# Resident expert biases picked by a one-hot operand, products of the taps on VectorE, and a weighted sum in two column tiles

**Profiler page.** The page is one execution under the profiler, slowest core; times in us unless marked ns, Lnnn a source line. Parts: engine busy times, 40 slices in busy tenths (PEclk is TensorE's granted clock), DMA queues, the critical chain, the costliest instruction groups (busy, mean ns, idle before and its releaser), DMA issues.

```text
span 1515.9 us, 20835 instructions
## 1 busy us (share of the span) xinstructions
PE 1313.0 (87%) x6981; PEld 620.1 (41%) x6982; DVE 505.0 (33%) x1104; ACT 241.0 (16%) x545; POOL 63.6 (4%) x74
## 2 busy tenths in 40 slices
PE   4996899997797889677997999577979999999997
PEld 2664565564535334122433343132433443343443
DVE  1246667565515313211223113111321312211323
ACT  1122333332501011000111001000110111010111
POOL 2003110100301000000000000000000000000000
PEclk8998999999898999878999999778999999999999
DMA  8104021110170599999989999999997999999845
GB/s 290 36 26 163 9 55 31 43 51 15 39 298 1 222 387 420 421 420 418 419 328 419 420 417 420 419 421 416 422 421 292 422 399 420 420 420 418 353 180 203
DMA packets 98203, 431.79 MB, mean 285 GB/s; under 512 B 19098, under 2 KB 27605, under 8 KB 65396
## 3 DMA queue, kind: packets, MB, share of 16 engines
q1 hardware_dynamic: 96862, 429.61, 70.3%
q0 software_dynamic: 688, 1.20, 0.3%
q10 hardware_dynamic: 622, 0.59, 0.1%
HBM read 429.51 MB, written 2.23 MB: 285 GB/s over the span
## 4 chain that ended last, share of the span: by engine, by line
PE 65%; DMA 15%; SPq 8%; DVE 4%; issue 3%; ACT 2%; DVEq 2%; ACTq 1%
PE bank L513 61%; DMA arena<-in_b_gate_up_dram 10%; SPq L330 5%; DMA arena<-in_w_gate_up_dram 4%; PE bank L516 4%; SPq L334 1%; SPq L357 1%; DVE arena L1310 1%; ACT arena L1072 1%; DMA arena<-in_w_in_dram 1%; DVE m L1310 1%; DMA arena<-in_conv_w_dram 1%; DVE arena L1313 0%; DVE m L1517 0%; DVEq L1582 0%
## 5 line engine op out<-in xcount | busy, mean ns | idle before, releaser
L513 PE MATMUL bank<-arena 128*32 128x512 f32 (+9 forms) x5768 | 1157.9, 534 | 45.9 <-ACT arena L1072 23.6
L513 PEld LDWEIGHTS bank<-arena 128*64 128x64 f32 (+3 forms) x5768 | 513.0, 153 | 662.7 <-issue 573.8
L1313 DVE TENSOR_SCALAR arena<-bank 128x512 f32<-128x512 f32 (+2 forms) x92 | 62.8, 682 | 709.6 <-PE bank L513 700.4
L1072 ACT ACTIVATE arena<-bank 128x256 f32<-128x256 f32 (+3 forms) x264 | 121.6, 487 | 431.0 <-PE bank L516 228.8
L513 PE MATMUL bank<-arena,cst 1*32 1x512 f32 (+5 forms) x308 | 55.0, 746 | 95.1 <-DMA arena<-in_b_gate_up_dram 86.1
L516 PE MATMUL bank<-cst,arena 128*128 128x128 f32 (+5 forms) x663 | 102.5, 285 | 39.1 <-DMA arena<-in_conv_w_dram 11.8
L1278 ACT ACTIVATE arena<-arena 128x512 f32<-128x512 f32 x36 | 22.7, 630 | 571.5 <-DVE arena L1313 571.5
L516 PEld LDWEIGHTS bank<-cst,arena 128*128 128x128 f32 (+5 forms) x663 | 78.3, 146 | 77.0 <-issue 45.4
L1310 DVE TENSOR_TENSOR arena<-arena,bank 128x512 f32<-128x512 f32 (+1 forms) x135 | 83.8, 679 | 19.4 <-PE bank L513 18.9
L1554 DVE TENSOR_REDUCE s<-arena 128x8 f32<-128x512 f32 x64 | 43.9, 686 | 77.5 <-ACT arena L1203 75.3
L513 PEld LDWEIGHTS bank<-arena,cst 1*32 1x32 f32 (+3 forms) x308 | 10.5, 139 | 127.9 <-issue 124.4
(11 more groups left out here) (175 smaller groups left out, 277.1 us busy)
## 6 DMA issues: line engine op xcount, KB each, us to landing
arena<-in_w_gate_up_dram SPq DMA_DIRECT2D x128, 2048.0 KB, 22.4
arena<-in_w_down_dram SPq DMA_DIRECT2D x64, 2048.0 KB, 18.9
arena<-in_cache_kv_latent_dram SPq DMA_DIRECT2D x64, 128.0 KB, 2.0
arena<-in_w_in_dram SPq DMA_DIRECT2D x2, 2048.0 KB, 19.7
arena<-in_w_out_dram SPq DMA_DIRECT2D x1, 4096.0 KB, 12.8
arena<-in_w_in_dram SPq DMA_DIRECT2D x2, 1344.0 KB, 11.5
arena<-in_w_uq_dram SPq DMA_DIRECT2D x1, 1152.0 KB, 6.9
arena<-in_x_prompt_dram SPq DMA_DIRECT2D x1, 1024.0 KB, 7.2
```

Source lines behind the costliest of these rows:

```text
L513: return pe.matmul(out, lhsT, rhs, start=a, stop=b)
L1072: return act.activation(out, in_, ACT.Copy)
L1313: return dve.tensor_scalar(out, a, s1, s2, op0, op1) if s2 is not None else dve.tensor_scalar(out, a, s1, None, op0)
```

**Old kernel.**

| | us |
|---|---|
| median of 3 runs | 1517.18 (1517.03 to 1518.53) |
| the profiled execution | 1517.81 |
| its span | 1515.9 |
| TensorE busy with matmuls | 1313.0 (87%) |
| VectorE busy | 505.0 (33%) |
| ScalarE busy | 241.0 (16%) |
| GpSimd busy | 63.6 (4%) |

**Reference program.**

```python
# convolution of the sampled rows: a window of 31 rows for each token, one tap set per channel
y = conv(buf, conv_w) + conv_b                       # buf: 30 state rows + 8 new rows per sequence

# attention of one sampled sequence over 8 cached pages of 128 rows and its own 8 rows
s = einsum('...qhd,...khd->...hqk', q, k) * ATTN_SCALE
p = softmax(s)                                       # 8 heads x 8 queries = 64 rows
o = einsum('...hqk,...khd->...qhd', p, v)

# experts: 320 tokens, the top 4 of 32 experts each
gu = xb @ w_gate_up[e] + b_gate_up[e]                # (1024) @ (1024 x 2048) + (2048)
gate = minimum(gu[:, :1024], 7.0)
up = clip(gu[:, 1024:], -7.0, 7.0)
h = (up + 1.0) * gate * sigmoid(1.702 * gate)
y = h @ w_down[e] + b_down[e]                        # (1024) @ (1024 x 1024)
```

**Patch.**

- The gate/up biases of all 32 experts are loaded once, by two transfers from GpSimd's queue before the experts: gates in partitions 0 to 31, ups in 32 to 63. The stationary operand of the bias matmul is no longer a row of ones but `mine`: ones in the row of the item's expert and zeros elsewhere. VectorE builds it with two operations per pair of items in `take_tokens`, from a table `owner` that routing fills.
- `bias_row`, and the waits that went with it, are gone.
- The products of windows and taps go from GpSimd to VectorE, at page 4 of the sequence that reduces them.
- The weighted sum alternates between the column halves of TensorE by the page's parity, so bank 7 holds two partial sums in partitions 0 to 63 and 64 to 127. Both are copied, and matmuls with `fold` (two identities on top of each other) transpose and add them. The sum of the probabilities is spread by one such matmul more, and the division comes after it.

```diff
@@ sync engine
-            def bias_row(e):
-                src = b_gate_up[0, bass.ds(e[0], 1), :]
-                sp.dma_start(bias[0:1, :], src[:, 0:DE]).then_inc(S("bias_in"), 16)
-                sp.dma_start(bias[32:33, :], src[:, DE:2 * DE]).then_inc(S("bias_in"), 16)
...
-            sp.wait_ge(S("moe_zero"), 2)
-            bias_row((0, 0))
...
-                sp.wait_ge(S("bias_used"), begin)
-                bias_row(e)
@@ gpsimd
-            def tap_products(c):
-                pool.tensor_tensor(s_prod.rearrange("p (s q) j -> p s q j", s=DEC_B), windows(c),
-                                   cw[:, 0:W * CC].rearrange("p (j c) -> p c j", c=CC)[:, bass.ds(c, 1), :].unsqueeze(1)
-                                   .broadcast_to([128, DEC_B, DEC_T, W]), ALU.mult).then_inc(S("s_prod"), 1)
-            tap_products(0)
...
-                pool.wait_ge(S("s_sum"), i + 1)
-                tap_products(i + 1)
...
-            pool.memset(bias, 0.0).then_inc(S("moe_zero"), 1)
+            for part in range(2):
+                pool.dma_start(bias[32 * part:32 * part + NE, :], b_gate_up[0, :, DE * part:DE * part + DE]).then_inc(S("bias_in"), 16)
+            pool.engine_nop().then_inc(S("moe_zero"), 1)
@@ tensor
                 for b in range(PAGES):
-                    mm(PS[7][0:64, 0:260], s_all[t][:, b, :], ck[t][:, b, ONE:CROW], b == 0, False)
+                    p = 64 * (b % 2)
+                    mm(PS[7][p:p + 64, 0:260], s_all[t][:, b, :], ck[t][:, b, ONE:CROW], b < 2, b == PAGES - 1)
                 mm(PS[7][0:64, 0:260], pn[:], ckv[:, 2, ONE:CROW], False, True).then_inc(S("ck_used"), 1)
...
                 pe.wait_ge(S("oc_n"), n + 1)
+                mm(PS[6][:, 384:448], den, fold[:], True, True)
                 for l in range(2):
-                    last = tr(PS[6][:, 256 + 128 * l:384 + 128 * l], ocn[:, 128 * l:128 * l + 128])
+                    last = mm(PS[6][:, 256 + 64 * l:320 + 64 * l], ocn[:, 4 + 128 * l:132 + 128 * l], fold[:], True, True)
...
-                pe.wait_ge(S("bias_in"), 32 * e + 32)
...
-                        last = mm(outs_[q], ones[row:row + 1, 0:m],
-                                  bias[row:row + 1, 512 * (q % 2):512 * (q % 2) + 512], True, False)
-                    last.then_inc(S("bias_used"), 1)
+                        mm(outs_[q], mine[row:row + NE, t, 0:m],
+                           bias[row:row + NE, 512 * (q % 2):512 * (q % 2) + 512], True, False)
...
+            pe.wait_ge(S("bias_in"), 32)
@@ vector
+            tt(fold[:], ident[:, 0:64], ident[:, 64:128], ALU.add)
...
-            def normalise(n):
+            def take_halves(n):
                 dve.wait_ge(S("ck_used"), n + 1)
-                dve.reciprocal(rden[0:64, 0:1], PS[7][0:64, 0:1])
-                dve.drain()
-                ts(ocn[0:64], PS[7][0:64, 4:260], rden[0:64, 0:1]).then_inc(S("oc_n"), 1)
+                dve.tensor_copy(ocn, PS[7][:, 0:260])
+                ts(den, ones, PS[7][:, 0:1])
+                dve.drain()
+                dve.engine_nop().then_inc(S("oc_n"), 1)
...
                 dve.wait_ge(S("oc_T"), n + 1)
+                dve.reciprocal(rden[:], PS[6][:, 384:448])
+                dve.drain()
...
-                dve.tensor_copy(dst, PS[6][:, 256:512].rearrange("p (l x) -> p l x", l=2)[:, :, 0:64].rearrange("p l (h q) -> p l h q", h=H)).then_inc(S("ocT"), 1)
+                tt(dst, PS[6][:, 256:384].rearrange("p (l h q) -> p l h q", l=2, h=H),
+                   rden[:].rearrange("p (h q) -> p h q", h=H).unsqueeze(1).broadcast_to([128, 2, H, DEC_T]),
+                   ALU.mult).then_inc(S("ocT"), 1)
...
+                    if chunk is not None and b == 4:
+                        tt(s_prod.rearrange("p (s q) j -> p s q j", s=DEC_B), windows(chunk),
+                           cw[:, 0:W * CC].rearrange("p (j c) -> p c j", c=CC)[:, bass.ds(chunk, 1), :].unsqueeze(1)
+                           .broadcast_to([128, DEC_B, DEC_T, W]), ALU.mult)
...
+            for q in (0, NE):
+                tt(owner[q:q + NE, :], tmpP[:], begun[:], ALU.mult)
...
             def take_tokens(v):
+                for t in range(2):
+                    ts(mine[0:2 * NE, t, :], ones[0:2 * NE, 0:SLOTS], owner[0:2 * NE, bass.ds(2 * v + t - 2, 1)])
```

More of the change, by code:

```diff
@@ L137, in decoder_layer @@
         sqr = view(take(PAGES * DR), PAGES, DR)
-        ocn = view(take(KVL), KVL)
+        ocn = view(take(4 + KVL), 4 + KVL)
+        den = view(take(128), 128)
         gkv = view(take(KVL), KVL)
@@ L177, in decoder_layer @@
         gsb = [view(take(512), 512) for _ in range(5)]
+        owner = view(take(ITEMS), ITEMS)
+        mine = view(take(2 * SLOTS), 2, SLOTS)
         assert o <= R_M
@@ L231, in decoder_layer @@
         pn = own("pn", [128, 64])
-        rden = own("rden", [128, 2])
+        fold = own("fold", [128, 64])
+        rden = own("rden", [128, 64])
         pt_sb = own("pt_sb", [1, DEC_B * PAGES], I32)
@@ L416, in _ @@
             pool.memset(qsr, 0.0)
-            pool.memset(ocn, 0.0)
             pool.memset(qsT, 0.0)
@@ L460, in _ @@
             rope_squares(0, 0, True)
-            pool.wait_ge(S("q_ss"), NC)
-            pool.wait_ge(S("k_ss"), NC)
-            pool.wait_ge(S("glu"), CC)
-            def tap_products(c):
-                pool.tensor_tensor(s_prod.rearrange("p (s q) j -> p s q j", s=DEC_B), windows(c),
-                                   cw[:, 0:W * CC].rearrange("p (j c) -> p c j", c=CC)[:, bass.ds(c, 1), :].unsqueeze(1)
-                                   .broadcast_to([128, DEC_B, DEC_T, W]), ALU.mult).then_inc(S("s_prod"), 1)
-            tap_products(0)
             pool.wait_ge(S("rows_ev"), 1)
@@ L1572, in sequence @@
                         if b == 5:
-                            normalise(n - 1)
+                            take_halves(n - 1)
                         if b == 6:
@@ L1576, in sequence @@
                     taps(4 * n + b // 2, b % 2)
+                    if chunk is not None and b == 4:
+                        tt(s_prod.rearrange("p (s q) j -> p s q j", s=DEC_B), windows(chunk),
+                           cw[:, 0:W * CC].rearrange("p (j c) -> p c j", c=CC)[:, bass.ds(chunk, 1), :].unsqueeze(1)
+                           .broadcast_to([128, DEC_B, DEC_T, W]), ALU.mult)
                     if chunk is not None and b == 7:
-                        dve.wait_ge(S("s_prod"), chunk + 1)
                         dve.tensor_reduce(acc[:, bass.ds(chunk, 1), SEQ:T].rearrange("p a b -> p (a b)"), s_prod,
-                                          X_AXIS, ALU.add).then_inc(S("s_sum"), 1)
+                                          X_AXIS, ALU.add)
                     dve.drain()
@@ L1592, in _ @@
             subtract(7, 1)
-            normalise(7)
+            take_halves(7)
             keep(7)
```

**Predicted.** TensorE was taken to bound sampled attention, the weight queue and TensorE in turns the experts. Attention's net 7 us and the experts' 13 us gave 1517 - 7 - 13 = 1497 us, between 1482 and 1511 us.

**After the run.** Faster: a run takes 2.3% less time than it did.

The changed kernel took 1482.01 us (1481.91 to 1483.61, four runs), the kernel before 1517.11 us in the same runs: a ratio of 0.9767, 95% interval 0.9756 to 0.9779. The profiled span fell from 1515.9 to 1480.1 us, by 35.8 us.

What follows compares the result with a forecast made beforehand.

Steps and rivals of the forecast that it cites:

- The products of taps: Sampled attention: four products moved from GpSimd to VectorE cost TensorE 4 to 8 us, against about 13 us saved there.
- The second half of the step: Sampled attention: each product takes an estimated 2.2 us on VectorE, two thirds busy, and half to all reaches TensorE.
- The column tiles: Sampled attention: weighted sums 1.9 us less a sequence, fold replacing transposes costs some 0.3 us; about 13 us off for eight.
- The wait for the bias rows: Experts: of 86.1 us waited, about 13 us won, by entering stretches where the queue runs dry some 5 us ahead.
- The one-hot operand and its matmuls: Experts: bias matmuls have the same columns and cost the same; building the operand hides under other matmuls.
- The strongest way to slower: Products hold TensorE 5.4 us each, 22 us against 13 saved; experts stay queue-bound: 1526 us; slower by over 0.2%: chance 0.06.

**Why the prediction was right about the direction, and wrong about one step's sign and about the size.**

The main cause of the outcome: the kernel was made 35 us faster by three things of which each was on the path. GpSimd's products of taps had held VectorE, and through it TensorE, for 10 us; the two column tiles took 10 us out of attention, which TensorE bounds; and the resident biases took 17 us out of the experts, about 11 us by ending a wait of up to 8.3 us at the start of an item, which cost TensorE time and clock, and about 5 us by ending two small transfers an expert in the weight queue. With each part alone the kernel took 1506.1, 1507.2 and 1501.8 us against 1518.5 us. I had forecast 1497 us, 20 us off the time before; the measured 1482.0 us is at the very edge of the range that I gave. Attention gave 19 us where I had 7 us, and the experts 17 us where I had 13 us.

- **The products of taps** were forecast to cost 4 to 8 us once VectorE had them. This is the step that failed, and in its sign: moving them gained 10 us, and with them alone on VectorE the kernel took 1506.1 us. That is some 16 us off, about as much as the whole forecast. I counted what VectorE would take on and not what GpSimd's products did to VectorE already. It stood in the trace of the kernel before: an operation of VectorE on two operands of 64x64 elements whose longest instance took 3444 ns while its median was 218 ns, with a GpSimd product over it; the mean of its group, about 1.0 us, hid it. The second half of the step failed too. A product takes 3.8 us on VectorE, not the 2.2 us that I estimated from a reduction over as many columns, and yet without any products the kernel took 1504.6 us, only 1.4 us less than with them on VectorE. VectorE was busy two thirds of the time there and TensorE close to all of it, so what is added to VectorE hides.
- **The column tiles** were forecast to give 13 us, and gave 10 to 11: with them alone the kernel took 1507.2 us, and attention ended 10.0 us sooner. The mechanism was right, and both sizes were a little off: the pages' matmuls fell from 3.72 to 1.97 us a sequence, 1.75 us less where I had 1.9 us, and the fold cost 0.78 us in place of 0.38 us for the transposes, 0.4 us net where I had 0.3 us.
- **The wait for the bias rows** was forecast to give about 13 us of its 86.1 us, by starting TensorE about 5 us sooner into the experts where it is the limit, so that the queue doesn't run dry. The reading held: after the change TensorE waits 83.3 us for weights instead, so most of the wait was never to be won. The two stretches in which the queue had run dry shrank from 8 and 11 us to about 3 us each. With the biases resident alone the kernel took 1501.8 us, and the three places where TensorE is the limit gave 4.6, 5.0 and 1.8 us of that. What the step lacked is the clock: behind waits of 7.9 us TensorE ran at a granted clock near 0.5 for some us, and its next matmuls took 3.8 and 3.1 us longer than at full clock, so by these rows much of the 5 us at each was clock and not the wait alone; no run takes the two apart.
- **The rows' own cost in the queue** had no term in the sum. It is some 5 us, more than the 4 us by which the experts gave more than I forecast. With the biases resident but the two 4 KB rows of each expert still sent through the queue, unread and asked for as early as before, the kernel took 1507.1 us in place of 1501.8 us. They use one of sixteen DMA engines, about 0.32 us an expert. In the kernel before, that engine fell 4.2 us behind the others over experts 9 to 21, while the queue's throughput looked full, and the 2 MB transfers were complete that much later.
- **The one-hot operand and its matmuls** (it replaces the row of ones before the bias) were forecast to cost nothing that shows, with bias matmuls as long as before. No run isolates them; the experts' gain of 16.9 us is net of them. The bias matmuls got shorter where the long wait ahead of them was gone: ahead of the second stretch in which the queue ran dry, eight of them took 1.09 us in place of 1.98 us. In the kernel before the granted clock was 0.51 there, and with the resident biases alone 1.00.
- **The strongest way to slower**, each product on VectorE holding TensorE for the full 5.4 us that it took on GpSimd, had the right duration and the wrong side: it was the kernel before in which 5.4 us products held another engine.

**What to carry to other kernels.**

Before moving work off GpSimd, or onto it, look for instructions of VectorE whose longest instance is many times their median, and see what GpSimd ran at that moment: the cost of a GpSimd operation may stand in VectorE's rows. Where two engines pass the limit between them (here the weight queue and TensorE), a wait is worth only what it takes from the stretches in which the queue runs dry; read the DMA share by stretches, not the sum of the waits, and read the granted clock behind each long wait. Keep tiny transfers out of a queue that must run full, or spread them over all its engines (which no run here tried): look at the marks of single engines, since the share and the GB/s don't show one that lags.

**What I had not expected of the hardware.**

- A full queue can move its 420 GB/s and still complete each transfer late: one mark of sixteen trailed the fifteenth by about 0.32 us more with each expert, up to 4.2 us, and only where the queue ran dry did it catch up.
- After 7.85 us of idle time the granted clock of TensorE was 0.51 over the eight us around its restart, and 76 matmuls took 21.46 us in place of 19.30 us.
- A product of 1984 columns of overlapping windows with broadcast taps takes 3.81 us on VectorE and 5.4 us on GpSimd, where a reduction over as many columns takes 2.21 us on VectorE.
- Two runs that differ by 0.3 us in an idle piece (3.37 and 3.04 us) differed much more in the clock granted afterwards: the second group of sixteen matmuls behind it took 3.64 us in one and 1.92 us in the other. What else set the clock apart isn't shown.
